# A semaphore and a turning job of their own for two weight rows of a hybrid decoder kernel

## The chip, the cores and the metric

The kernel runs on one core of one Trainium2 chip. The metric is the device time of one execution in microseconds, as the median of several runs; a smaller time is better. Engines are called PE (TensorE matmul), PEld (its weight load), DVE (VectorE), ACT (ScalarE), POOL (GpSimd) and SP (SyncE).

## What is computed

One step of a two-layer decoder trunk for 256 prompt rows and 8 sample rows that share all weights (width 1024, all in 32-bit floats). Ahead of the layers, keys and values are made of 256 memory rows for both layers. That is the part that matters here:

```python
def rmsnorm(x, g):
    y = xf * lax.rsqrt(jnp.mean(xf * xf, axis=-1, keepdims=True) + RMS_EPS)
    return (y * g.astype(jnp.float32)).astype(x.dtype)

def memory_kv(mem, g, w_k, w_v):
    mn = rmsnorm(mem, g)
    k = (mn @ w_k).reshape(b, m, XATTN_HEADS, XATTN_HEAD_DIM)
    v = (mn @ w_v).reshape(b, m, XATTN_HEADS, XATTN_HEAD_DIM)
    return k, v

for i in range(DEPTH):
    k, v = memory_kv(mem_prompt, norm_mem[i], w_xk[i], w_xv[i])
```

Then come layer 0 (a chunked spatial-gating mixer, cross-attention over the memory, a dense SwiGLU), layer 1 (a convolution mixer, cross-attention, eight SwiGLU experts of which each row takes two) and a last norm. The last norm of the result and the experts' outputs make up most of the time.

## The kernel before

All engine programs are written by hand, each engine's instructions in one fixed order, with semaphores between them. The dense weights come in 1 MB pieces (`PIECES`), in the order of their use; the first four are the key weights of layer 0 (stage `k0`), then the value weights (`v0`), then the mixer. SP loads piece n into one of six `raw` places and waits, from piece 6 on, until DVE is done with piece n-6. ACT rounds a piece to `whi` (line 1137), DVE makes the rest `wlo` (line 1532), and PE multiplies hi by hi, hi by lo and lo by hi (lines 698 to 700, 48 matmuls a piece).

Everything else that PE writes to PSUM runs through "jobs": a table `AUX` numbers them, job n uses bank 4 + n mod 4, PE waits in `aux()` until job n-4 has been copied out (`aux_free`), and says with `aux_ready` that a job is done. The jobs are numbered in the order in which PE does them, which is the order of the list at line 153.

The small weights (norm gains, layer-norm rows, the 31 convolution taps: 44 rows of 1024) come as `rows`: ACT issues nine DMAs at line 1191, the first of which is `norm_mem`, and three for the taps at line 1195. They lie with channels along the free axis; PE turns them (job `vec`, line 722), and DVE copies the result to `vecs` (line 1668), whose columns are then per-channel scales.

The start of the kernel runs like this. DVE sums the squares of the memory rows (line 1659), ACT takes the root (line 1198), DVE inverts it (line 1662) and makes two diagonal tiles `spread` (line 1666). PE turns the rows in job `vec`, and then turns and scales the memory rows by `spread` in four jobs `mem_t` (line 737). ACT scales them by the gain to `mh` (line 1203), DVE makes the rest `ml` (line 1674), and PE begins the first key piece, with a wait for each of its eight `ml` slices. After that piece PE turns the input rows `x_in` in eight jobs `x_t`, which DVE copies to `hT` (line 1546), and the mixer's spatial weights `ws_in`, and goes on with the other three key pieces.

Of the kernel before, what the change touches and what calls it, by code (L numbers as in the profile page):

```python
# [12 lines left out]
P = 128  # L13
D = 1024
KT = D // P
# [22 lines left out]
PC = 256  # L38


(V_MIX, V_XATT, V_FFN, V_MEM, V_ALNG, V_ALNB, V_BDW, V_BLNG, V_BLNB, V_DW) = (0, 2, 4, 6, 8, 9, 10, 11, 12, 13)
NV = V_DW + TAPS

PE_CONV = (5, 6, 7)
# [104 lines left out]
AUX, _n = {}, 0  # L149
_ATT = [("rms_xatt", 1), ("q_bc", 12), ("scores_l", 2), ("q_bd", 4), ("scores_r", 2), ("s_t", 1), ("p_t", 4), ("ps_t", 1),  # L150
        ("o_t", 4), ("s_o", 2), ("os_t", 1)]
for _name, _count in (
    [("vec", 1), ("mem_t", 4), ("x_t", 8), ("ws_t", 2), ("ws_0", 1), ("rms_mix0", 1), ("k_tok0", 4), ("ln_a0", 1), ("ln_b0", 1),
     ("v_smp", 2), ("v_tok", 4), ("mixed", 4)] + [(n + "0", c) for n, c in _ATT]
    + [("rms_ffn0", 1), ("rms_mix1", 1), ("state_t", 4), ("pconv", len(PE_CONV)), ("ln_a1", 1), ("k_tok1", 4), ("ln_b1", 1), ("c_tok", 4)]
    + [(n + "1", c) for n, c in _ATT] + [("ya", 3), ("route", 1), ("yb", 3), ("pos", 2)]
):
    AUX[_name] = _n
    _n += _count
# [42 lines left out]
def build_step(nc, ctx, a, out):  # L202
# [12 lines left out]
    def sem(name):  # L215
        return ctx.enter_context(nc.semaphore(name))
# [5 lines left out]
    vecs = at("vecs", [P, KT, NV], F32)  # L222
# [26 lines left out]
    rows = at("rows", [P, 3, P], F32, e_off + 37376)  # L249
# [77 lines left out]
    aux_ready = sem("aux_ready")  # L327
# [3 lines left out]
        sem(n) for n in ("x_done", "xn_done", "xh_done", "xoh_done", "osh_done", "mh_done", "m_done", "sq_done"))  # L331
    consts, ld_x, ld_rows, ld_ws, ld_misc, ld_state, ld_wr, ld_grow = (
        sem(n) for n in ("consts", "ld_x", "ld_rows", "ld_ws", "ld_misc", "ld_state", "ld_wr", "ld_grow"))
    ld_mem = [sem(f"ld_mem{m}") for m in range(2)]
    kv_in = [sem(f"kv{i}_in") for i in range(3)]
    mem_sum, mem_root, mem_n, ws_masked, kst_out, vm_out, stored, eps_set = (
# [92 lines left out]
    def job_out(name, j=0):  # L429

        n = job_no(name, j)
        return aux_free[n % 4], n // 4 + 1

    def job_bank(name, j=0):
        return bank[4 + job_no(name, j) % 4]
# [228 lines left out]
    def _(pe):  # L664
        def aux(name, j=0):

            n = job_no(name, j)
            if n >= 4:
                pe.wait_ge(aux_free[n % 4], n // 4)
            return bank[4 + n % 4]  # L670

        def product(stage, count, hi, lo, ready=None, tokens_stationary=False, start=0, post=None):

            for n in range(FIRST[stage] + start, FIRST[stage] + start + count):
                _, k0, nk, _, opens, closes = PIECES[n]
                g = GROUP[n]
                pe.wait_ge(lo_done, n + 1)
                for o in range(2):
                    b = 2 * (g % 2) + o
                    if opens and g >= 2:  # L680
                        pe.wait_ge(evac[b], g // 2)
                    for k in range(nk):
                        if ready is not None and n == FIRST[stage] and o == 0:
                            pe.wait_ge(ready[0], ready[1] + k + 1)
                        w_hi = whi[:, n % SPLIT, k * PC:(k + 1) * PC]
                        w_lo = wlo[:, n % SPLIT, k * PC:(k + 1) * PC]
                        first, last = opens and k == 0, closes and k == nk - 1
                        if tokens_stationary:
                            x_hi, x_lo = hi[:, k0 + k, o * P:(o + 1) * P], lo[:, k0 + k, o * P:(o + 1) * P]
                            y = bank[b][:, 0:PC]  # L690
                            pe.matmul(y, x_hi, w_hi, start=first, stop=False)
                            pe.matmul(y, x_hi, w_lo, start=False, stop=False)
                            mm = pe.matmul(y, x_lo, w_hi, start=False, stop=last)
                        else:
                            x_hi, x_lo = hi[:, k0 + k, :], lo[:, k0 + k, :]
                            y = bank[b][:, 0:hi.shape[2]]
                            cols = slice(o * P, (o + 1) * P)
                            pe.matmul(y, w_hi[:, cols], x_hi, start=first, stop=False)  # L698
                            pe.matmul(y, w_hi[:, cols], x_lo, start=False, stop=False)  # L699
                            mm = pe.matmul(y, w_lo[:, cols], x_hi, start=False, stop=last)  # L700
                    if o == 0 and closes:
                        mm.then_inc(tile0_done, 1)
                mm.then_inc(piece_done, 1)
                if post is not None:
                    post(n)
# [15 lines left out]
        def turn(dst, src, rows_):  # L721
            return pe.transpose(dst, src, ident[0:rows_, 0:rows_])  # L722

        pe.wait_ge(consts, 2)
        pe.wait_ge(ld_rows, 16 * 12)
        y = aux("vec")
        for t in range(3):
            n_rows = min(P, NV * KT - t * P)
            mm = turn(y[:, t * P:t * P + n_rows], rows[0:n_rows, t, :], n_rows)
        mm.then_inc(aux_ready, 1)  # L730
        pe.wait_ge(mem_n, 2)
        for j in range(4):
            y = aux("mem_t", j)
            for kk in range(2):
                for m in range(2):
                    k = 2 * j + kk
                    mm = pe.matmul(y[:, kk * MEM + m * P:kk * MEM + (m + 1) * P], mem_in[:, m, k * P:(k + 1) * P],
                                   spread[:, m, :], start=(kk == 0 and m == 0), stop=True, skip_group_check=True)
            mm.then_inc(aux_ready, 1)
        product("k0", 1, mh[:, :, :], ml[:, :, :], (m_done, 0))  # L740
        pe.wait_ge(ld_x, 32)
        for k in range(KT):
            y = aux("x_t", k)
# [4 lines left out]
        for j in range(2):  # L748
            y = aux("ws_t", j)
            for gg in range(4):  # L750
                mm = turn(y[:, gg * P:(gg + 1) * P], ws_in[:, 4 * j + gg, :], P)
# [40 lines left out]
        for j in range(2):  # L792
            y = aux("v_smp", j)
            for kk in range(4):
                mm = turn(y[0:TS, kk * P:(kk + 1) * P], vT[:, 4 * j + kk, TP:T], P)
            mm.then_inc(aux_ready, 1)
        for j in range(4):
            y = aux("v_tok", j)
            c, half = j // 2, j % 2
            for kk in range(4):  # L800
                mm = turn(y[:, kk * P:(kk + 1) * P], vT[:, 4 * half + kk, c * CHUNK:(c + 1) * CHUNK], P)
# [3 lines left out]
        for j in range(4):  # L805
            y = aux("mixed", j)
# [102 lines left out]
        for j in range(4):  # L909
            y = aux("state_t", j)  # L910
# [10 lines left out]
        for j in range(4):  # L921
            y = aux("c_tok", j)
# [45 lines left out]
        y = aux("pos", 0)  # L968
# [155 lines left out]
    def _(act):  # L1124
# [53 lines left out]
            pieces(stage, count - 1, post, start=1)  # L1178

        def memory_hi(i, dst):  # L1180
            act.wait_ge(*job_out("vec"))
            act.wait_ge(*job_out("mem_t", 3))
            for k in range(KT):
                act.activation(dst[:, k, 0:MEM], memT[:, k, :], ACT.Copy, scale=vecs[:, k, V_MEM + i:V_MEM + i + 1])\
                    .then_inc(mh_done, 1)


        for v0, n, name in ((V_MEM, 2, "norm_mem"), (V_MIX, 2, "norm_mix"), (V_XATT, 2, "norm_xattn"), (V_FFN, 2, "norm_ffn"),
                            (V_ALNG, 1, "a_ln_g"), (V_ALNB, 1, "a_ln_b"), (V_BDW, 1, "b_b_dw"), (V_BLNG, 1, "b_ln_g"),
                            (V_BLNB, 1, "b_ln_b")):  # L1190
            act.dma_start(rows[v0 * KT:(v0 + n) * KT, 0, :], a[name].rearrange("v (k p) -> (v k) p", p=P)).then_inc(ld_rows, 16)
        for t in range(3):
            j0, j1 = max(0, 16 * t - V_DW), min(TAPS, 16 * (t + 1) - V_DW)
            r = (V_DW + j0 - 16 * t) * KT
# [2 lines left out]
        act.wait_ge(eps_set, 1)  # L1197
        act.activation(small[:, 4:6], small[:, 2:4], ACT.Sqrt, bias=eps_r, scale=1.0 / D).then_inc(mem_root, 1)
        split(0)
        act.wait_ge(*job_out("vec"))  # L1200
        for k in range(KT):
            act.wait_ge(aux_ready, AUX["mem_t"] + k // 2 + 1)
            act.activation(mh[:, k, :], job_bank("mem_t", k // 2)[:, (k % 2) * MEM:(k % 2 + 1) * MEM], ACT.Copy,
# [317 lines left out]
    def _(dve):  # L1521
# [6 lines left out]
        def split(n):  # L1528

            dve.wait_ge(hi_done, n + 1)  # L1530
            w = width(n)
            dve.tensor_tensor(wlo[:, n % SPLIT, 0:w], raw[:, n % RAW, 0:w], whi[:, n % SPLIT, 0:w].bitcast(F32),  # L1532
                              ALU.subtract).then_inc(lo_done, 1)
# [123 lines left out]
        for m in range(2):  # L1657
            dve.wait_ge(ld_mem[m], 16)
            dve.tensor_tensor_reduce(sq[:, :, :].rearrange("p k t -> p (k t)")[:, m * D:(m + 1) * D], mem_in[:, m, :],
                                     mem_in[:, m, :], 1.0, 0.0, ALU.mult, ALU.add, small[:, 2 + m:3 + m]).then_inc(mem_sum, 1)  # L1660
        dve.wait_ge(mem_root, 1)
        own(dve.reciprocal(small[:, 6:8], small[:, 4:6]))
        own.settle()
        dve.wait_ge(consts, 2)
        for m in range(2):
            dve.tensor_scalar(spread[:, m, :], ident[:, :], small[:, 6 + m:7 + m], None, ALU.mult).then_inc(mem_n, 1)
        dve.wait_ge(aux_ready, AUX["vec"] + 1)
        dve.tensor_copy(vecs[:, :, :].rearrange("p k v -> p v k"), job_bank("vec")[:, 0:NV * KT].rearrange("p (v k) -> p v k", k=KT))\
            .then_inc(job_out("vec")[0], 1)
        split(0)  # L1670
        dve.wait_ge(*job_out("vec"))
        for k in range(KT):
            dve.wait_ge(mh_done, 2 * (k // 2) + 2)
            dve.scalar_tensor_tensor(out=ml[:, k, :], in0=job_bank("mem_t", k // 2)[:, (k % 2) * MEM:(k % 2 + 1) * MEM],
                                     scalar=vecs[:, k, V_MEM:V_MEM + 1], in1=mh[:, k, :].bitcast(F32), op0=ALU.mult,
                                     op1=ALU.subtract).then_inc(m_done, 1)
        split(1)
        for k in range(KT):
            job_copy("x_t", k, hT[:, k, :], P, T)
        dve.wait_ge(mem_sum, 2)  # L1680
# [512 lines left out]
```

## Time and profile before

| | us |
|---|---|
| median of three runs (1782.38, 1780.69, 1782.11) | 1782.11 |
| profiled execution: span from its first to its last instruction | 1778.5 |
| median less span: what lies around the span | 3.6 |
| PE busy in the span | 1696.1 |

The span is read from one execution; no separate total is given for it, so the median less the span is taken for what lies around it. The three runs lie within 1.7 us.

### The profile page before, as it was taken

What the parts mean: (1) busy time and instruction counts of PE and PEld (TensorE: products, weight loads), DVE (VectorE), ACT (ScalarE), POOL (GpSimd) and SP (SyncE); (2) the same over time, 40 slices, a digit from 0 to 9 for tenths busy, and PEclk for the clock granted to TensorE, in tenths of its full rate; (3) what the DMA queues carried; (4) which work ended last, traced back from release to release, by engine and by line L of the source; (5) the groups of instructions that cost most, each with busy time, mean ns of one, the idle gap of its engine ahead of it and who ended that gap; (6) DMA issues with size and microseconds to landing.
All of it is one profiled execution on the core that took longest, in us unless ns stands there. A gap on an engine that the chain in (4) does not pass through costs nothing.

```text
span 1778.5 us, 23527 instructions
## 1 busy us (share of the span) xinstructions
PE 1696.1 (95%) x9542; PEld 1458.2 (82%) x9542; DVE 1403.3 (79%) x1632; ACT 1110.5 (62%) x1163; POOL 90.6 (5%) x94
## 2 busy tenths in 40 slices
PE   7998989999999889879999999999999999999997
PEld 6988659999998787578888888888888888888875
DVE  6566856665579968447888988888889889888897
ACT  4543654443444457537777777777777777777775
POOL 1000110000001011100001000000010000000000
PEclk9999999999999999879999999999999999999999
DMA  9645854655652357448999999999999999999993
GB/s 328 221 144 178 286 190 154 190 171 172 221 169 95 123 189 269 169 143 306 374 369 380 375 372 384 369 378 381 368 379 377 369 386 371 376 383 370 377 384 142
DMA packets 286375, 505.92 MB, mean 284 GB/s; under 512 B 8294, under 2 KB 100806, under 8 KB 285716
## 3 DMA queue, kind: packets, MB, share of 16 engines
q1 hardware_dynamic: 271904, 449.41, 71.5%
q0 software_dynamic: 13856, 54.75, 8.4%
q8 instruction: 78, 1.28, 0.3%
q14 instruction: 37, 0.30, 0.0%
q10 hardware_dynamic: 500, 0.18, 0.0%
HBM read 491.93 MB, written 13.33 MB: 284 GB/s over the span
## 4 chain that ended last, share of the span: by engine, by line
PE 87%; DVE 9%; ACT 2%; issue 1%; DMA 1%; ACTq 0%; DVEq 0%; POOLq 0%
PE bank L1068 17%; PE bank L1070 17%; PE bank L1069 17%; PE bank L698 8%; PE bank L699 8%; PE bank L700 8%; DVE cv L1874 4%; PE bank L722 3%; DVE wlo L1532 1%; PE bank L714 1%; PE bank L829 1%; PE bank L886 1%; PE bank L878 1%; DVE kv L1739 1%; DVE wlo L1986 1%
## 5 line engine op out<-in xcount | busy, mean ns | idle before, releaser
L1986 DVE TENSOR_TENSOR wlo<-raw,whi 128x2048 fp32r<-128x2048 f32 x333 | 762.0, 2289 | 110.1 <-ACT whi L1430 109.1
L1430 ACT ACTIVATE whi<-raw 128x2048 fp32r<-128x2048 f32 x333 | 638.5, 1918 | 210.3 <-PE bank L1070 210.3
L1068 PE MATMUL bank<-whi,xeh 128*128 128x512 f32 x896 | 361.4, 403 | 1.8 <-DVE wlo L1986 1.2
L1070 PE MATMUL bank<-whi,xel 128*128 128x512 f32 x896 | 352.4, 393 | 0.0
L1069 PE MATMUL bank<-wlo,xeh 128*128 128x512 f32 x896 | 349.6, 390 | 0.0
L698 PE MATMUL bank<-xh,whi 128*128 128x264 f32 (+1 forms) x1056 | 307.1, 291 | 15.0 <-DVE xl L1603 8.0
L1532 DVE TENSOR_TENSOR wlo<-raw,whi 128x2048 fp32r<-128x2048 f32 (+1 forms) x93 | 211.7, 2276 | 126.4 <-ACT whi L1137 125.9
L699 PE MATMUL bank<-xl,whi 128*128 128x264 f32 (+1 forms) x1056 | 301.3, 285 | 0.0
L700 PE MATMUL bank<-xh,wlo 128*128 128x264 f32 (+1 forms) x1056 | 301.1, 285 | 0.0
L1137 ACT ACTIVATE whi<-raw 128x2048 fp32r<-128x2048 f32 (+1 forms) x93 | 175.8, 1890 | 138.4 <-PE bank L700 137.2
L698 PEld LDWEIGHTS bank<-xh,whi 128*128 128x128 f32 x1056 | 200.9, 190 | 17.7 <-issue 17.2
L699 PEld LDWEIGHTS bank<-xl,whi 128*128 128x128 f32 x1056 | 201.1, 190 | 1.2 <-issue 1.0
L1070 PEld LDWEIGHTS bank<-whi,xel 128*128 128x128 f32 x896 | 168.9, 189 | 39.1
L700 PEld LDWEIGHTS bank<-xh,wlo 128*128 128x128 f32 x1056 | 200.1, 189 | 0.0
L1068 PEld LDWEIGHTS bank<-whi,xeh 128*128 128x128 f32 x896 | 169.6, 189 | 34.8 <-DVE wlo L1986 2.8
L1069 PEld LDWEIGHTS bank<-wlo,xeh 128*128 128x128 f32 x896 | 169.2, 189 | 33.8
L1068 PE MATMUL bank<-whi,hTh 128*128 128x512 f32 x448 | 177.0, 395 | 0.0
L1070 PE MATMUL bank<-whi,hTl 128*128 128x512 f32 x448 | 175.7, 392 | 0.0
L1069 PE MATMUL bank<-wlo,hTh 128*128 128x512 f32 x448 | 174.3, 389 | 0.0
L1070 PEld LDWEIGHTS bank<-whi,hTl 128*128 128x128 f32 x448 | 84.2, 188 | 19.6
L1069 PEld LDWEIGHTS bank<-wlo,hTh 128*128 128x128 f32 x448 | 84.2, 188 | 18.3
L1068 PEld LDWEIGHTS bank<-whi,hTh 128*128 128x128 f32 x448 | 84.5, 189 | 17.5 <-issue 0.8
(324 smaller groups left out, 1872.6 us busy)
## 6 DMA issues: line engine op xcount, KB each, us to landing
raw<-in_moe_w_gate SPq DMA_DIRECT2D x112, 1024.0 KB, 6.2
raw<-in_moe_w_up SPq DMA_DIRECT2D x112, 1024.0 KB, 6.4
raw<-in_moe_w_down SPq DMA_DIRECT2D x112, 1024.0 KB, 6.5
kv<-in_cache_mem_k POOLq DMA_DIRECT2D x16, 1024.0 KB, 6.2
raw<-in_b_w_pw SPq DMA_DIRECT2D x12, 1024.0 KB, 5.2
raw<-in_ffn_w_gate SPq DMA_DIRECT2D x11, 1024.0 KB, 5.4
raw<-in_ffn_w_up SPq DMA_DIRECT2D x11, 1024.0 KB, 5.3
raw<-in_w_xk SPq DMA_DIRECT2D x8, 1024.0 KB, 8.7
```

Source lines behind the costliest of these rows:

```text
L698: pe.matmul(y, w_hi[:, cols], x_hi, start=first, stop=False)
L699: pe.matmul(y, w_hi[:, cols], x_lo, start=False, stop=False)
L700: mm = pe.matmul(y, w_lo[:, cols], x_hi, start=False, stop=last)
L722: return pe.transpose(dst, src, ident[0:rows_, 0:rows_])
L1068: pe.matmul(y[:, :], x_hi, w_hi, start=starts, stop=False)
L1069: pe.matmul(y[:, :], x_hi, w_lo, start=False, stop=False)
L1070: mm = pe.matmul(y[:, :], x_lo, w_hi, start=False, stop=stops)
L1137: act.activation(whi[:, n % SPLIT, 0:w], raw[:, n % RAW, 0:w], ACT.Copy).then_inc(hi_done, 1)
L1430: act.activation(whi[:, n % SPLIT, :], raw[:, n % RAW, :], ACT.Copy).then_inc(hi_done, 1)
L1532: dve.tensor_tensor(wlo[:, n % SPLIT, 0:w], raw[:, n % RAW, 0:w], whi[:, n % SPLIT, 0:w].bitcast(F32), ALU.subtract).then_inc(lo_done, 1)
L1874: own(dve.scalar_tensor_tensor(out=cv[:, k, 0:TP], in0=ce[:, k, j:j + TP], scalar=w, in1=cv[:, k, 0:TP], op0=ALU.mult, op1=ALU.add))
L1986: dve.tensor_tensor(wlo[:, n % SPLIT, :], raw[:, n % RAW, :], whi[:, n % SPLIT, :].bitcast(F32), ALU.subtract).then_inc(lo_done, 1)
```

## The change

`norm_mem` gets its own semaphore `ld_gain`, and the places of the rows are renumbered so that its two rows (16 rows of 128) are the first of `rows`. PE begins with a job `gain` that turns only these 16 rows and waits only for their load. The job `vec`, which turns all 44 rows as before, now stands behind the first key piece and ahead of `x_t`; it waits for the eleven other loads. DVE copies the two gains to `vecs` ahead of the inverse root, and the other 42 columns behind the second piece's `wlo`. `memory_hi`, the first `mh` and the first `ml` wait for `gain` where they waited for `vec`. POOL's load of `bsb` still waits for `vec`, since it overwrites `rows`.

```diff
-(V_MIX, V_XATT, V_FFN, V_MEM, V_ALNG, V_ALNB, V_BDW, V_BLNG, V_BLNB, V_DW) = (0, 2, 4, 6, 8, 9, 10, 11, 12, 13)
+(V_MEM, V_MIX, V_XATT, V_FFN, V_ALNG, V_ALNB, V_BDW, V_BLNG, V_BLNB, V_DW) = (0, 2, 4, 6, 8, 9, 10, 11, 12, 13)
...
-    [("vec", 1), ("mem_t", 4), ("x_t", 8), ("ws_t", 2), ("ws_0", 1), ("rms_mix0", 1), ("k_tok0", 4), ("ln_a0", 1), ("ln_b0", 1),
+    [("gain", 1), ("mem_t", 4), ("vec", 1), ("x_t", 8), ("ws_t", 2), ("ws_0", 1), ("rms_mix0", 1), ("k_tok0", 4), ("ln_a0", 1), ("ln_b0", 1),
...
         pe.wait_ge(consts, 2)
-        pe.wait_ge(ld_rows, 16 * 12)
-        y = aux("vec")
-        for t in range(3):
-            n_rows = min(P, NV * KT - t * P)
-            mm = turn(y[:, t * P:t * P + n_rows], rows[0:n_rows, t, :], n_rows)
-        mm.then_inc(aux_ready, 1)
+        pe.wait_ge(ld_gain, 16)
+        turn(aux("gain")[:, 0:2 * KT], rows[0:2 * KT, 0, :], 2 * KT).then_inc(aux_ready, 1)
         pe.wait_ge(mem_n, 2)
...
         product("k0", 1, mh[:, :, :], ml[:, :, :], (m_done, 0))
+        pe.wait_ge(ld_gain, 16)
+        pe.wait_ge(ld_rows, 16 * 11)
+        y = aux("vec")
+        for t in range(3):
+            n_rows = min(P, NV * KT - t * P)
+            mm = turn(y[:, t * P:t * P + n_rows], rows[0:n_rows, t, :], n_rows)
+        mm.then_inc(aux_ready, 1)
         pe.wait_ge(ld_x, 32)
...
-            act.dma_start(rows[v0 * KT:(v0 + n) * KT, 0, :], a[name].rearrange("v (k p) -> (v k) p", p=P)).then_inc(ld_rows, 16)
+            act.dma_start(rows[v0 * KT:(v0 + n) * KT, 0, :], a[name].rearrange("v (k p) -> (v k) p", p=P))\
+                .then_inc(ld_gain if v0 == V_MEM else ld_rows, 16)
...
         split(0)
-        act.wait_ge(*job_out("vec"))
+        act.wait_ge(*job_out("gain"))
...
+        dve.wait_ge(aux_ready, AUX["gain"] + 1)
+        dve.tensor_copy(vecs[:, :, V_MEM:V_MEM + 2].rearrange("p k v -> p v k"),
+                        job_bank("gain")[:, 0:2 * KT].rearrange("p (v k) -> p v k", k=KT)).then_inc(job_out("gain")[0], 1)
         dve.wait_ge(mem_root, 1)
...
-        dve.wait_ge(aux_ready, AUX["vec"] + 1)
-        dve.tensor_copy(vecs[:, :, :].rearrange("p k v -> p v k"), job_bank("vec")[:, 0:NV * KT].rearrange("p (v k) -> p v k", k=KT))\
-            .then_inc(job_out("vec")[0], 1)
         split(0)
-        dve.wait_ge(*job_out("vec"))
+        dve.wait_ge(*job_out("gain"))
...
         split(1)
+        dve.wait_ge(aux_ready, AUX["vec"] + 1)
+        dve.tensor_copy(vecs[:, :, 2:NV].rearrange("p k v -> p v k"),
+                        job_bank("vec")[:, 2 * KT:NV * KT].rearrange("p (v k) -> p v k", k=KT)).then_inc(job_out("vec")[0], 1)
```

How instructions move on PE is seen at two places. At PE's start, before (line, operation, output and inputs, shape):

```order
L722 MATMUL bank<-ident,rows 128x128 x2
L722 MATMUL bank<-ident,rows 128x96
L737 MATMUL bank<-spread,mem_in 128x128 x16
L698 MATMUL bank<-mh,whi 128x256
L699 MATMUL bank<-ml,whi 128x256
```

PE's start in the changed kernel, where lines 723, 734, 699 and 700 are the former 722, 737, 698 and 699:

```order
L723 MATMUL bank<-ident,rows 128x16
L734 MATMUL bank<-spread,mem_in 128x128 x16
L699 MATMUL bank<-mh,whi 128x256
L700 MATMUL bank<-ml,whi 128x256
L701 MATMUL bank<-mh,wlo 128x256
```

One turn of 16 rows stands where the three large turns stood, and these now come behind the first key piece. There the changed PE program has, with the last matmul of the piece first:

```order
L701 MATMUL bank<-mh,wlo 128x256
L723 MATMUL bank<-ident,rows 128x128 x2
L723 MATMUL bank<-ident,rows 128x96
L723 MATMUL bank<-ident,x_in 128x128 x2
L723 MATMUL bank<-ident,x_in 128x8
```

On DVE, from the inverse root to the copies of the turned input, the program before is:

```order
L1662 RECIPROCAL small<-small 128x2
L1666 TENSOR_SCALAR spread<-ident,small 128x128 x2
L1668 COPY vecs<-bank 128x44x8
L1532 TENSOR_TENSOR wlo<-raw,whi 128x2048
L1674 SCALAR_TENSOR_TENSOR ml<-bank,vecs,mh 128x256 x8
L1532 TENSOR_TENSOR wlo<-raw,whi 128x2048
L1546 COPY hT<-bank 128x264 x8
```

The same stretch of DVE in the changed kernel (each line number five higher in the helpers, and eight higher from the inverse root to `spread`):

```order
L1667 COPY vecs<-bank 128x2x8
L1670 RECIPROCAL small<-small 128x2
L1674 TENSOR_SCALAR spread<-ident,small 128x128 x2
L1537 TENSOR_TENSOR wlo<-raw,whi 128x2048
L1679 SCALAR_TENSOR_TENSOR ml<-bank,vecs,mh 128x256 x8
L1537 TENSOR_TENSOR wlo<-raw,whi 128x2048
L1684 COPY vecs<-bank 128x42x8
L1551 COPY hT<-bank 128x264 x8
```

The small copy moved ahead of the inverse root, and the large one from ahead of the first `wlo` to behind the second.

## Rows read from the trace of the kernel before

**Rows 1.** The page: span, PE's busy time, the chain that ended last.

```profile
span 1778.5 us, 23527 instructions
...
PE 1696.1 (95%) x9542; PEld 1458.2 (82%) x9542; DVE 1403.3 (79%) x1632; ACT 1110.5 (62%) x1163; POOL 90.6 (5%) x94
...
PE 87%; DVE 9%; ACT 2%; issue 1%; DMA 1%; ACTq 0%; DVEq 0%; POOLq 0%
```

**Rows 2.** Waits of PE over the run: us in total, times, longest.

```profile
PE bank L722 <- DMA rows<-in_b_w_dw: 12.3, 1, 12.3
```

**Rows 3.** The chain that ended last, its first 30 us: start, us, what.

```profile
5.87 6.26 DMA rows<-in_b_w_dw
```

**Rows 4.** PE in order of time: start us, length us, line, tiles, count.

```profile
12.26 0.82 PE L722 MATMUL bank<-ident,rows 128*128 128x128 f32 x3 [12.26 <-DMA rows<-in_b_w_dw]
12.88 5.56 PE L737 MATMUL bank<-spread,mem_in 128*128 128x128 f32 x32
18.19 0.36 PE L698 MATMUL bank<-mh,whi 128*128 128x256 f32 x1
...
23.81 0.28 PE L700 MATMUL bank<-mh,wlo 128*128 128x256 f32 x1
...
23.93 4.20 PE L722 MATMUL bank<-ident,x_in 128*128 128x128 f32 x24
...
28.06 1.09 PE L722 MATMUL bank<-ident,ws_in 128*128 128x128 f32 x8
```

**Rows 5.** DVE in order of time, from the inverse root to the input copies.

```profile
8.04 0.17 DVE L1662 RECIPROCAL small<-small 128x2 f32<-128x2 f32 x1 [0.70 <-ACT small L1198]
8.24 0.48 DVE L1666 TENSOR_SCALAR spread<-ident,small 128x128 f32<-128x128 f32 x2
13.12 0.79 DVE L1668 COPY vecs<-bank 128x352 f32<-128x352 f32 x1 [4.40 <-PE bank L722]
13.75 2.28 DVE L1532 TENSOR_TENSOR wlo<-raw,whi 128x2048 fp32r<-128x2048 f32 x1
...
15.95 0.86 DVE L1674 SCALAR_TENSOR_TENSOR ml<-bank,vecs,mh 128x256 fp32r<-128x256 f32 x2
17.46 2.76 DVE L1674 SCALAR_TENSOR_TENSOR ml<-bank,vecs,mh 128x256 fp32r<-128x256 f32 x6 [0.65 <-ACT mh L1203]
21.15 2.29 DVE L1532 TENSOR_TENSOR wlo<-raw,whi 128x2048 fp32r<-128x2048 f32 x1 [0.93 <-ACT whi L1137]
24.50 0.43 DVE L1546 COPY hT<-bank 128x264 f32<-128x264 f32 x1 [1.06 <-PE bank L722]
```

**Rows 6.** ACT in order of time, its work for the first key piece.

```profile
9.19 1.91 ACT L1137 ACTIVATE whi<-raw 128x2048 fp32r<-128x2048 f32 x1 [1.19 <-DMA raw<-in_w_xk]
14.94 0.84 ACT L1203 ACTIVATE mh<-bank,vecs 128x256 fp32r<-128x256 f32 x2 [3.84 <-PE bank L737]
...
21.01 2.05 ACT L1151 ACTIVATE memT<-bank 128x512 f32<-128x512 f32 x4
```

**Rows 7.** Packets and MB of ACT's DMA queue, to 3.85 and to 12.2 us.

```profile
q10 hardware_dynamic: 32, 0.01, 3.1%
...
q10 hardware_dynamic: 500, 0.18, 6.9%
```

**Rows 8.** Line 737 on PE, 12.8 to 16.3 and 16.7 to 18.3 us: ns min/median/max.

```profile
L737 PE MATMUL bank<-spread,mem_in x16: 421/422/471, 12.9 to 16.1; 128*128 128x128 f32 x16
...
L737 PE MATMUL bank<-spread,mem_in x16: 275/276/421, 16.3 to 18.2; 128*128 128x128 f32 x16
```

**Rows 9.** Stretch 12 to 24 us: busy times, granted clock, DMA share, GB/s.

```profile
12.00:24.00 12.00, 11.74 (x84) 11.77 (x85) 8.61 (x11) 8.04 (x14) 0.72 (x1) 1.00 1.08 351
```

**Rows 10.** The second key piece's load, issued at 2.2 to 2.8: us to landing.

```profile
raw<-in_w_xk SPq DMA_DIRECT2D x1, 1024.0 KB, 10.4
```

**Rows 11.** POOL's first load, which waits for the input rows too.

```profile
16.25 0.72 POOL L511 DMA_DIRECT2D bsb<-in_a_b_s  x1 [14.70 <-DMA x_in<-in_x_sample]
```

**Rows 12.** Waits of SP's load queue over the run.

```profile
SPq L455 <- DVE wlo L1532: 600.2, 83, 51.9
```

More of the change, by code:

```diff
@@ L333, in build_step @@
         sem(n) for n in ("consts", "ld_x", "ld_rows", "ld_ws", "ld_misc", "ld_state", "ld_wr", "ld_grow"))
+    ld_gain = sem("ld_gain")
     ld_mem = [sem(f"ld_mem{m}") for m in range(2)]
@@ L1199, in _ @@
         split(0)
-        act.wait_ge(*job_out("vec"))
+        act.wait_ge(*job_out("gain"))
         for k in range(KT):
```

## The prediction

> **What bounds the kernel now.** I read the page first. PE is busy for 1696.1 of 1778.5 us and holds 87% of the chain that ended last [rows 1], so time taken from PE's path early in the kernel should come off the end, unless something on a clock of its own stands in between. Then I read the list of waits for PE alone: its longest single wait of the whole run is the first one, 12.3 us, for the DMA of the convolution taps into `rows` [rows 2]. The chain of the first 30 us names the same load: 6.26 us from 5.87 us on [rows 3]. In PE's order of time the reader is to see what hangs on it: the three turns of the rows begin at 12.26, the memory turns at 12.88, the first key piece at 18.19, its last matmul at 23.81, the input turns at 23.93, and from there PE has no gap that matters in this stage [rows 4].
>
> The order of time of DVE shows that the memory turns could have begun sooner. Their other operand, `spread`, is done at 8.24 + 0.48 = 8.72 us [rows 5]. PE stands from 8.72 to 12.26 only for rows of which the first key piece needs two.
>
> **The load of the two rows.** `norm_mem` is the first of ACT's DMAs. ACT's DMA queue has moved 32 packets by 3.85 us and 500 by 12.2 us [rows 7]; 32 is 16 rows and 16 short packets besides, which fits the first DMA and no more. So I take it to land before 5 us. The trace shows no landing of its own for it: the bounds are 3.85 us (all 32 packets just moved) and 12.2 us (it lands with the last). The price is nothing up to about 7 us, since DVE and PE are then still without work for it.
>
> **The gain job.** PE's turn of 16 rows and DVE's copy of 16 columns are in no row of before. For the turn the nearest is 0.82 us for three large ones [rows 4]; PE is idle then, so its price is nothing. For the copy the bounds are nothing and 0.79 us, the time of the 352-column copy [rows 5]; the 264-column one takes 0.43 us, and I take 0.2. DVE has 0.70 us idle just ahead of its inverse root, waiting for ACT [rows 5], which hides it; if it took the whole 0.79 us, `spread` would be 0.1 us late.
>
> **The memory turns.** The first one should start near 9.0 us: `spread` at 8.72, and some 0.3 us to hand over, an estimate. How long the 32 take hangs on PE's pace. Before, the first 16 take 422 ns each and start between 12.9 and 16.1, 15 steps of 0.21 us; the later ones take 276 ns [rows 8], and at 12 to 24 us the table of stretches gives a granted clock of 1.00 throughout, by which it would be 2.4 GHz [rows 9]. By its pace PE runs the first 16 as at the lower level, 1.2 GHz, and the rest as at the higher. Ahead of the change stood three row turns and 16 or 17 memory turns without a pause. The 16 later ones start between 16.3 and 18.2 with the change in their first step, 0.12 us each. In the new order PE does one small turn, idles, and starts at 9.0. I take it that again 20 turns are slow, now all of them memory turns: 4.2 us, and 12 fast ones take 1.4: they end at 14.6, and the first key piece can start there and not at 18.19, **3.6 us sooner**.
>
> **What else the first key piece waits for.** ACT's `whi` of it starts at 9.19, when its load lands, and takes 1.91 us [rows 6]: 11.10, unchanged. DVE's `wlo` stood behind the `vecs` copy and started at 13.75; now it can start at 11.15 and ends at 13.4 (2.28 us [rows 5]). Then come eight `ml`, two in 0.86 us [rows 5], 0.43 each at most: 16.9 for the last. ACT's eight `mh`, two in 0.84 us [rows 6], follow PE's turns in pairs; the last ends about 1 us after the last turn, 15.7. PE needs `ml` number 8 only after seven steps of three matmuls. The piece takes 18.19 to 23.81, 5.62 us for 47 steps, 0.12 each, so 14.6 + 7 x 0.36 = 17.1. DVE is just ahead of PE, and the piece ends 3.6 us sooner, at 20.2.
>
> **The moved turns.** They now stand on PE's path. Eight turns of 128 rows for the spatial weights take 1.09 us [rows 4], 0.14 each, so I take 0.4 for three. The bounds are 0.3 and 0.82, the whole of line 722 at the slow pace [rows 4]. They need the bank of the first memory job, which ACT frees by the first of four `memT` copies, 2.05 us together [rows 6]. Ahead of that ACT makes the second `whi`, of the piece that lands at about 2.3 + 10.4 = 12.7 [rows 10]: 15.7 + 1.9 + 0.5 = 18.1, before 20.2. All rows landed at 12.13, 5.87 + 6.26 [rows 3]; the input rows by 16.25 [rows 11]. DVE's large copy, about 0.76 us (42 columns of 44), finds its second `wlo` done: the last `ml` at 16.9 and 2.29 us [rows 5] give 19.2. It holds back the first two input copies; one of those takes 0.43 [rows 5], eight turns take 4.20 [rows 4], 0.525 each, so DVE has caught up with the third. Nothing is late behind it. POOL's `bsb` load goes from 16.25 to about 22 and is not needed before the mixer.
>
> **The sum.** 3.6 - 0.4 = 3.2 us sooner from the input turns on. I let it all through: the loads from piece 6 on wait for DVE's `wlo` (83 waits, 600.2 us in total [rows 12]), so they move with the work, and no other engine has a time of its own. Span 1778.5 - 3.2 = 1775.3; with 3.6 us around it as now, **1778.9 us**. The profiled span stands 3.6 under the median of runs that lie between 1780.69 and 1782.38.
>
> The Trainium skill, page "TensorE: Matmul & The Clock Gate", section "What's actually happening", says that the number of slow matmuls at a kernel's start varies from run to run of the same kernel. One trace cannot show that. By that rule the gain would not be 3.2 us in each run but lie between the 2.1 and the 3.4 us of the next part; by the trace alone it is 3.2.
>
> **The rivals.**
> *The pace changes late.* If all 32 memory turns go at 0.21 us, they end at 9.0 + 6.7 = 15.7, 2.5 us sooner than 18.19; less 0.4, the gain is 2.1: 1780.0. For it speaks that one trace gives one time of change and that the single small turn does nothing to bring it on. The other way, with an early change, DVE bounds: `ml` 8 at 16.9, then 26 steps of 0.12 to the last matmul at 20.0, 3.8 us under 23.81; a gain of 3.4 after the turns, or 3.5 with their lower bound: 1778.6.
> *The rows land together.* If `norm_mem` lands only near 12.1, PE starts its memory turns at about 12.5 instead of 12.88 and pays 0.4 for the turns later: 1782.1, no change. Against it stand the 32 packets by 3.85 us.
> *Slower: PE stops at the moved turns.* They wait for a bank that ACT frees behind the second piece's `whi`. If ACT is late, PE stands with its input turns behind it, and DVE and the squares behind those. It breaks even where the bank comes free 3.2 us late, at 23.4, which wants the second `whi` to start at 21.0; before it was free to copy at 21.01 [rows 6]. At 25 us the time is 1783.7, and it would be slower by more than 0.2% from 27 us on. Against it: the piece lands at 12.7 [rows 10], and ACT's work ahead of it is earlier by 3 us.
>
> **How the numbers follow.** About 0.2%, 3.56 us, is what a measurement of this kernel can tell from no change, and the forecast lies just inside it. Chances: the forecast 0.66, the late change 0.20, rows together or another gate in place of the load 0.09, slower 0.05. In the forecast's own case (1778.6 to 1779.6) rather more than half of the runs' medians would fall short of 1778.55, or lie over it by their own scatter of some 0.8 us: 0.34 of the 0.66 counts as faster, and 0.04 from gains that I did not see. That gives faster 0.38, same 0.57, slower 0.05. The range goes from the largest gain, 3.5, and the scatter of 0.8 under the lowest run (1780.69 - 3.5 - 0.8 = 1776.4) to a gain of 0.9, between late change and no change: 1781.2.
>
> **What the new profile would show.** Right: PE's gain turn before 6 us, memory turns from 9.0, the first key piece from 14 to 15 us, no wait of PE at the moved turns, the input turns near 20.7. Wrong: a PE wait for the `gain` load or for the moved job's bank; the first `ml` or the first `wlo` as what PE waits for at the key piece for long; all memory turns at 422 ns; or the input turns early by 3.2 us and the end of the span not.

## The result, and the profile after

The changed kernel takes 1777.01 us (median of 12 runs, 1773.64 to 1777.58); before, measured beside it, takes 1780.92 (12 runs, 1777.22 to 1783.75). The ratio is 0.9974 with a 95% interval of 0.9966 to 0.9981: 4.6 us by the ratio, 3.9 by the medians, where 3.2 was forecast. Two later measurements of the same pair gave 0.9982 (0.9974 to 0.9991) and 0.9979 (0.9970 to 0.9988); the mean of the three is 0.9978, 3.9 us. (A ratio is the time over that of the kernel before, measured beside it.) The profiled execution took 1777.43 us with a span of 1775.7, so 1.7 us lie around the span, not 3.6.

PE in order of time in the changed kernel (start us, length us, line, tiles, count):

```profile
3.89 0.25 PE L723 MATMUL bank<-ident,rows 16*128 16x16 f32 x1 [3.89 <-DMA rows<-in_norm_mem]
8.81 6.62 PE L734 MATMUL bank<-spread,mem_in 128*128 128x128 f32 x32 [4.67 <-DVE spread L1674]
15.19 0.37 PE L699 MATMUL bank<-mh,whi 128*128 128x256 f32 x1
...
20.73 0.46 PE L723 MATMUL bank<-ident,rows 128*128 128x128 f32 x3
21.03 4.20 PE L723 MATMUL bank<-ident,x_in 128*128 128x128 f32 x24
```

Against [rows 4]: the rows' two gains landed before 3.9 us, PE now waits for `spread`, the memory turns start at 8.81 and not at 12.88, the key piece at 15.19 and not at 18.19, and the input turns at 21.03 and not at 23.93. The memory turns themselves became longer, 6.62 us for 5.56. They are 16 matmuls, and each leaves two records in the trace; the "32 turns" of the prediction are these 32 records. The line's table up to 14.5 us says why they took longer (ns min/median/max; compare [rows 8]): the first 26 records are slow ones, where before it was 17.

```profile
L734 PE MATMUL bank<-spread,mem_in x26: 421/421/579, 8.8 to 14.3; 128*128 128x128 f32 x26
```

DVE from the gain's copy to the large copy, against [rows 5]:

```profile
7.33 0.18 DVE L1667 COPY vecs<-bank 128x16 f32<-128x16 f32 x1
8.07 0.17 DVE L1670 RECIPROCAL small<-small 128x2 f32<-128x2 f32 x1 [0.57 <-ACT small L1203]
8.28 0.48 DVE L1674 TENSOR_SCALAR spread<-ident,small 128x128 f32<-128x128 f32 x2
11.22 2.29 DVE L1537 TENSOR_TENSOR wlo<-raw,whi 128x2048 fp32r<-128x2048 f32 x1 [2.46 <-ACT whi L1141]
13.43 2.66 DVE L1679 SCALAR_TENSOR_TENSOR ml<-bank,vecs,mh 128x256 fp32r<-128x256 f32 x6
16.34 0.88 DVE L1679 SCALAR_TENSOR_TENSOR ml<-bank,vecs,mh 128x256 fp32r<-128x256 f32 x2 [0.25 <-ACT mh L1208]
18.15 2.29 DVE L1537 TENSOR_TENSOR wlo<-raw,whi 128x2048 fp32r<-128x2048 f32 x1 [0.93 <-ACT whi L1141]
21.23 0.77 DVE L1684 COPY vecs<-bank 128x336 f32<-128x336 f32 x1 [0.79 <-PE bank L723]
```

The small copy costs 0.18 us in a hole where DVE still waits 0.57 us for ACT. `wlo` starts at 11.22, and the last `ml` ends at 17.22, where the forecast had 11.15 and 16.9. On ACT, the copies that free the job banks come in time (first of four from 18.0; the moved turns need it at 20.7):

```profile
16.20 1.92 ACT L1141 ACTIVATE whi<-raw 128x2048 fp32r<-128x2048 f32 x1
18.00 2.06 ACT L1155 ACTIVATE memT<-bank 128x512 f32<-128x512 f32 x4
```

So the start did what it was to do, and the two profiled spans differ by 2.8 us, close to the 2.9 at the input turns. What the start does not explain is why the timed gain is larger.

### The profile page after: what moved, and what is told of

It reads as the page before. It is cut to its first block, busy times and chain, and to the rows that moved or that the text cites. A ratio compares the mean times of both kernels' runs of the same rounds, so it can differ in the third digit from the quotient of the medians.

```text
span 1775.7 us, 23531 instructions
## 1 busy us (share of the span) xinstructions
PE 1697.3 (96%) x9543; PEld 1458.5 (82%) x9543; DVE 1403.0 (79%) x1633; ACT 1110.6 (63%) x1163; POOL 90.7 (5%) x94
## 3 DMA queue, kind: packets, MB, share of 16 engines
HBM read 491.93 MB, written 13.33 MB: 285 GB/s over the span
## 4 chain that ended last, share of the span: by engine, by line
PE 86%; DVE 10%; ACT 2%; issue 1%; DMA 1%; ACTq 0%; DVEq 0%; POOLq 0%
PE bank L1072 17%; PE bank L1074 17%; PE bank L1073 17%; PE bank L699 8%; PE bank L700 8%; PE bank L701 8%; DVE cv L1882 4%; PE bank L723 3%; DVE wlo L1537 1%; PE bank L715 1%; PE bank L833 1%; PE bank L882 1%; PE bank L890 1%; DVE kv L1747 1%; DVE wlo L1994 1%
```

## The experiments

**Both kernels again, unchanged.** They test whether the start alone gains and the rest scatters, or whether the change moved work out of one slow stretch.

> The kernel before, unchanged, timed against itself. Two theories of why the change gained 3.9 us by medians (0.9974 as a ratio, which is 4.6 us) where 3.2 us was forecast and the two profiled spans differ by 2.8. Theory A: the start gives about 3 us in every run, and the rest is scatter of the stretches in which the granted clock is at half further on, which move from run to run in any kernel. Then this ratio is 1.000, the runs of this one kernel lie some 5 us apart, and the long ones have the lower mean clock. Theory B: the stretches at half clock sit at the same places in each run of one kernel, and the change moved the work out of one of them. Then the runs of this kernel lie within 1 us, and its trace has the half-clock stretches where the first trace of before had them: 139.5 to 146.3, 716 to 727 and 785 to 802 us.

> The changed kernel, unchanged, on another run. Theory A (start 3 us, the rest scatter): the ratio comes nearer to the start's own share, 0.9982 to 0.9984, and its trace shows the input turns 2.5 to 3.5 us sooner than before, with other half-clock stretches than the first trace of the changed kernel. Theory B (a stretch at half clock avoided in each run): 0.9974 again, and the stretch at 717 to 727 us at full clock, as in the first trace of the changed kernel.

Before against itself: 0.9999 (0.9991 to 1.0008), eleven runs from 1779.23 us, at a mean granted clock of 0.985, to 1782.99 at 0.982. The granted clock is the share of TensorE's full clock that the profile shows as granted: 1.00 is 2.4 GHz, and in a half-clock stretch it is at 1.2. The changed kernel: 0.9982, runs from 1775.84 to 1780.46; the input turns of the two traces are 1.9 us apart (22.77 and 20.89), where 2.5 to 3.5 was expected. The half-clock stretches come in the same parts of the kernel, but not with the same extent in each run. The two rows below are the windows view of 700 to 730 us, in the first trace of before and then in its second; the granted clock is the third figure from the end (0.77 and 0.94), ahead of the DMA share and GB/s:

```profile
700.00:730.00 30.00, 23.24 (x80) 17.27 (x80) 18.47 (x71) 17.75 (x48) 4.28 (x6) 0.77 0.78 291
```

```profile
700.00:730.00 30.00, 22.50 (x95) 16.95 (x94) 21.50 (x86) 20.10 (x57) 5.16 (x7) 0.94 0.87 320
```

The prediction of a fixed stretch that the change avoids (theory B) falls: of the five traces of before in the table further down, four have 0.77 in this stretch and one 0.94; the five of the changed kernel have 0.89, 0.89, 0.83, 0.77 and 0.94. And the runs of before lie 3.8 us apart, not 1.

**The moved turns alone.** PE's first job waits for all loads again, the rest of the change stays:

```diff
         pe.wait_ge(ld_gain, 16)
+        pe.wait_ge(ld_rows, 16 * 11)
         turn(aux("gain")[:, 0:2 * KT], rows[0:2 * KT, 0, :], 2 * KT).then_inc(aux_ready, 1)
```

> The moved turns alone: the large job stays behind the first key piece, but PE's first job waits for all twelve loads, as before. Both theories of the start: memory turns at about 12.5 us and not 12.88, the first key piece from 17.8, the moved turns 0.3 to 0.4 us later on, so the input turns at 23.8 where before had 23.9: ratio 1.000 within 0.001. If the gain came from the moved order or the copies on DVE and not from the earlier start, it would stay at 0.9974 to 0.998.

1.0005 (0.9996 to 1.0013). The ratio is as expected, the start is not: the input turns begin at 24.86 us, and the memory turns at 13.33. DVE shows the reason:

```profile
12.51 0.19 DVE L1668 COPY vecs<-bank 128x16 f32<-128x16 f32 x1 [4.90 <-PE bank L723]
12.60 0.15 DVE L1671 RECIPROCAL small<-small 128x2 f32<-128x2 f32 x1
12.79 0.48 DVE L1675 TENSOR_SCALAR spread<-ident,small 128x128 f32<-128x128 f32 x2
```

The gain's copy stands ahead of the inverse root on DVE, so a late gain holds `spread` too. In the changed kernel this order is free only because the load lands early. A second edit moves the copy behind `spread` as well:

```diff
-        dve.wait_ge(aux_ready, AUX["gain"] + 1)
-        dve.tensor_copy(vecs[:, :, V_MEM:V_MEM + 2].rearrange("p k v -> p v k"),
...
         dve.wait_ge(mem_root, 1)
...
             dve.tensor_scalar(spread[:, m, :], ident[:, :], small[:, 6 + m:7 + m], None, ALU.mult).then_inc(mem_n, 1)
+        dve.wait_ge(aux_ready, AUX["gain"] + 1)
+        dve.tensor_copy(vecs[:, :, V_MEM:V_MEM + 2].rearrange("p k v -> p v k"),
...
```

> Once more the moved turns alone: PE's first job waits for all twelve loads, and DVE copies the two gains only behind spread, so that spread is not held by them as it was in the first attempt (memory turns at 13.33 us there). Memory turns from 12.5, first key piece from 17.2 to 18.0 by the pace of the turns, input turns 22.9 to 23.9 us: ratio 1.000 within 0.001. If the moved order itself gains, 0.998.

0.9996 (0.9987 to 1.0005): no change. The memory turns start at 12.19 and 28 of the 32 records are slow, so the key piece starts late and the input turns at 24.57:

```profile
12.19 6.77 PE L735 MATMUL bank<-spread,mem_in 128*128 128x128 f32 x32
18.72 0.37 PE L699 MATMUL bank<-mh,whi 128*128 128x256 f32 x1
```

The moved order by itself gains nothing: without the earlier start the change is worth nothing in time.

**The large job ahead of the first key piece.** PE's order alone is changed, and `product("k0", ...)` stands behind the three turns:

```diff
-        product("k0", 1, mh[:, :, :], ml[:, :, :], (m_done, 0))
         pe.wait_ge(ld_gain, 16)
         pe.wait_ge(ld_rows, 16 * 11)
         y = aux("vec")
...
         mm.then_inc(aux_ready, 1)
+        product("k0", 1, mh[:, :, :], ml[:, :, :], (m_done, 0))
```

> The changed kernel with the large turning job just ahead of the first key piece and not behind it. If the moved turns can stand anywhere at 0.3 us, this is as fast as the changed kernel, 0.9975 to 0.9982. If the bank of the first memory job is what counts (the rival on the slower side), PE stops from about 15.2 us, after the memory turns, until ACT has made the second whi and the first memT copy, about 18.6 us in the trace of the changed kernel; the key piece then starts at 19.0 us where before had 18.2, and the input turns at 24.6: ratio 1.000 to 1.001, the whole gain lost.

1.0013 (1.0004 to 1.0022), slower than before. PE stops for the job bank, as the rival on the slower side has it:

```profile
8.72 5.69 PE L734 MATMUL bank<-spread,mem_in 128*128 128x128 f32 x32 [4.72 <-DVE spread L1674]
17.72 0.49 PE L723 MATMUL bank<-ident,rows 128*128 128x128 f32 x3 [3.31 <-ACT memT L1155]
17.99 0.37 PE L699 MATMUL bank<-mh,whi 128*128 128x256 f32 x1
```

The place of the moved turns is therefore part of the gain: three turns of 0.49 us cost 3.31 us of waiting there. The traced start is no later than before (input turns at 23.54, where 24.6 was expected), though the kernel is slower by 2.3 us. Its eleven runs have a mean granted clock of 0.981, those of before beside it 0.983, so part of the slowness comes with the clock. And the traced execution, 1780.98 us, was the fastest of eleven with a median of 1785.16, so the others' starts are not seen.

**PE at full pace in the start.** Matmuls on constants, whose result nothing reads, are added while PE waits, to the changed kernel (11, ahead of the wait for `spread`) and to before (34, ahead of the wait for the rows). In the changed kernel:

```diff
+        for _ in range(WARM):
+            pe.matmul(bank[3][:, 0:P], ones[:, :], ident[:, :], start=True, stop=True)
         pe.wait_ge(mem_n, 2)
```

> The changed kernel with 11 further matmuls of 128x128 on constants between the gain turn and the memory turns, whose result nothing reads; PE is busy from 3.9 to about 8.7 us. If PE's pace in the memory turns is a term of the start, as forecast, they now go at full pace: 32 in 3.6 us, from 8.9 to about 12.5, and DVE's ml becomes what the first key piece waits for: it starts near 13.9 and its last matmul near 20.0, 0.6 us sooner than in the changed kernel (20.6): ratio to before lower than the changed kernel's by 0.0003 to 0.0005. If the pace is set by something else than PE's own work, the turns keep 421 ns each up to 14.5 us and nothing is gained.

> The kernel before with 34 further matmuls of 128x128 on constants while PE waits for the rows, whose result nothing reads. The memory turns then go at full pace, 12.6 to 16.1 us; DVE's ml follow its wlo, which ends at 16.0, and end at 19.4, and the input turns start at 22.6. With the changed kernel's warm counterpart at 19.98 this is the gain of the change with the pace out of it: 2.6 us. Ratio to before 0.9990 to 1.0000. If the start's pace had no part in the input turns' start, they would stay at 23.9.

In the changed kernel so filled the memory turns take 3.84 us and PE then waits for DVE, as forecast for an early change of pace:

```profile
8.69 3.84 PE L737 MATMUL bank<-spread,mem_in 128*128 128x128 f32 x32 [0.56 <-DVE spread L1677]
13.83 0.36 PE L700 MATMUL bank<-mh,whi 128*128 128x256 f32 x1 [1.31 <-DVE ml L1682]
...
19.98 1.32 PE L724 MATMUL bank<-ident,x_in 128*128 128x128 f32 x7
```

and in before:

```profile
12.27 3.76 PE L740 MATMUL bank<-spread,mem_in 128*128 128x128 f32 x32
...
21.87 1.32 PE L723 MATMUL bank<-ident,x_in 128*128 128x128 f32 x7
```

No record of the turns is slow now, at most 377 ns in the one and 299 in the other: PE's own work ahead of them sets their pace. At full pace the change is worth 21.87 - 19.98 = 1.9 us at the input turns, not the 2.6 expected: before, too, became faster than I had it (21.9, not 22.6). In time: 0.9983 (0.9973 to 0.9992) for the changed kernel so filled, no more than without; 0.9985 (0.9974 to 0.9996) for before, a larger gain than the 0.9990 to 1.0000 expected. The 0.9 us that the changed kernel's start gained is within the scatter, and so is the pair: the two ratios differ by 0.4 us with some 2.6 on either side, which does not tell 1.9 us from nothing.

**The later waits filled too.** On top of the filled start, 18 such matmuls stand where PE waits for the first expert's tokens, in both kernels; then, in the changed kernel alone, 14 more in each attention, ahead of the turns of the softmax's output. The two edits, as they stand in the changed kernel:

```diff
             indices(ps, 0, first=opens)
+            if opens:
+                for _ in range(FILL):
+                    pe.matmul(bank[3][:, 0:P], ones[:, :], ident[:, :], start=True, stop=True)
             tokens_turned(ps, 0, 0)
...
             mm.then_inc(aux_ready, 1)
+            for _ in range(FILL_P):
+                pe.matmul(bank[3][:, 0:P], ones[:, :], ident[:, :], start=True, stop=True)
             for j in range(4):
```

> The changed kernel with the warm start and 18 further matmuls of 128x128 on constants where PE waits some 6.6 us for the first expert's tokens (784 to 791 us), whose result nothing reads. If the stretch at half clock from 776 to 800 us costs what its rows say (14 expert matmuls at 0.43 us and not at 0.23), the experts' first piece goes at full clock and the kernel gains 2.5 to 3 us over its counterpart without the filling: ratio to before 0.9960 to 0.9970, mean clock 0.986 or more, and runs that lie closer together. If the half clock there is not brought on by PE's waiting, the ratio is as without the filling, 0.998.

> The kernel before with both fillings: matmuls on constants while PE waits for the rows, and while it waits for the first expert's tokens. Its pair with the same fillings in the changed kernel reached 0.9962. With the pace out of the start the change is worth what the input turns show, 21.86 us here and about 20.1 there: 1.7 to 1.9 us, so 0.9971 to 0.9974 here. If the change gains 3 to 4 us whatever PE's pace, this is 0.9980 to 0.9985.

> The changed kernel with both fillings and 14 further matmuls on constants in each attention, where PE waits 4.4 us for the scaled scores. If the half-clock stretches at 212 to 226 and 704 to 727 us come of that wait and cost half their matmul time, 1 to 3 us come off, 0.9945 to 0.9958, with a mean clock of 0.987 or more; if the matmuls themselves hold up the turns behind them at half pace, 14 x 0.43 = 6.0 us against 4.4 us of wait, it is as without them, 0.996 to 0.997.

In this order: 0.9962 (0.9949 to 0.9975), 0.9988 (0.9979 to 0.9998) and 0.9950 (0.9937 to 0.9964, median 1770.39 us; five runs, as in the first). The first expert's first matmuls took 0.63 us each in the changed kernel's first trace and take 0.39 to 0.40 here. From 765 to 805 us the granted clock is 0.79 in both kernels with this filling, 0.66 to 0.74 in the ten traces without. The row of the changed kernel, and that of the kernel with the expert filling:

```profile
794.24 0.63 PE L1073 MATMUL bank<-wlo,xeh 128*128 128x512 f32 x1
```

```profile
786.65 6.82 PE L1108 MATMUL bank<-ident,ones 128*128 128x128 f32 x36
...
795.74 0.40 PE L1077 MATMUL bank<-wlo,xeh 128*128 128x512 f32 x1
```

With the attentions filled as well, the stretch from 700 to 730 us shows a granted clock of 1.00, where the ten traces of the two unfilled kernels have 0.77 to 0.94:

```profile
700.00:730.00 30.00, 24.77 (x116) 16.22 (x115) 21.03 (x72) 20.63 (x57) 5.20 (x8) 1.00 0.84 304
```

That last kernel beats both: 0.9950 against before, 10.3 us by the medians measured together (1780.70). At the waits that were filled, the half-clock stretches became shorter or went, as far as one trace of each kernel shows: there they are a cost of PE's waits. Where nothing was filled the clock stayed as it was (120 to 150 us: 0.89, as in eight of the ten traces). The pair with equal fillings, 0.9962 and 0.9988, differs by 4.6 us with some 2.9 on either side; the starts of the two traces (21.96 and 20.28) differ by 1.7. The expected 0.9971 to 0.9974 for before was missed, and 0.9988 is nearer to the 0.9980 to 0.9985 that stood for a gain of 3 to 4 us at any pace; the pair is too rough to say more.

**Starts and the rest, once more.** Both kernels unchanged, two more measurements and four more traced executions.

> The kernel before, unchanged, for one more start in a trace and for the size of the gain. Ratio 1.000. The input turns start anywhere from 22.7 to 25 us, by when PE's pace doubles: 22.77 and 23.93 so far, with 10 and 17 slow memory turns.

> The changed kernel, unchanged, for the same. Theory A, refined: the start is worth 2 to 4 us by the run, because a late doubling of PE's pace delays the input turns before by 0.1 us a slow turn, and in the changed kernel only as far as DVE's ml are not later still; so the input turns start between 20.0 and 21.6 us and the ratio is 0.9975 to 0.9984, 3 to 4.4 us. The forecast's 3.2 us alone for every run would be 0.9982.

> The kernel before, one more traced execution. Three traces so far: the input turns at 23.93, 22.77 and 24.16 us, and 1756.0 us from there to the end of the span on average. If the start holds the whole gain, more starts of this kernel lie later (up to 25 us) and the mean of its starts goes up towards 24.5; if the rest holds a part of it, the part behind the input turns stays above that of the changed kernel by 1 us or more.

> The changed kernel, one more traced execution. Three traces so far: the input turns at 21.03, 20.89 and 21.01, each with 26 or 27 slow memory turns, and 1756.0 us from there on average. If the start holds the whole gain, some starts come with an earlier doubling of the pace, at 20.0 to 20.6; if the rest holds a part of it, the part behind the input turns falls under 1755 on average.

> As the other look at the kernel before: input turns between 22.7 and 25 us, 1753 to 1760 us from there on.

> As the other look at the changed kernel: input turns between 20.0 and 21.6 us, 1753 to 1760 us from there on.

1.0003 (0.9994 to 1.0012) and 0.9979 (0.9970 to 0.9988). Slow turns are records over 380 ns; the rest is the span less the start of the input turns.

| trace | slow turns of 32 | input turns, us | rest, us | span, us |
|---|---|---|---|---|
| before, 1st | 17 | 23.93 | 1754.6 | 1778.5 |
| before, 2nd | 10 | 22.77 | 1757.2 | 1780.0 |
| before, 3rd | 21 | 24.17 | 1756.3 | 1780.5 |
| before, 4th | 14 | 23.24 | 1755.8 | 1779.0 |
| before, 5th | 25 | 24.68 | 1755.4 | 1780.1 |
| changed, 1st | 26 | 21.03 | 1754.7 | 1775.7 |
| changed, 2nd | 26 | 20.89 | 1753.2 | 1774.1 |
| changed, 3rd | 27 | 21.01 | 1760.0 | 1781.0 |
| changed, 4th | 21 | 20.71 | 1755.2 | 1775.9 |
| changed, 5th | 24 | 20.80 | 1756.4 | 1777.2 |

Two rows show the ends for before, the second trace and the third:

```profile
12.64 4.82 PE L737 MATMUL bank<-spread,mem_in 128*128 128x128 f32 x32
```

```profile
12.71 5.96 PE L737 MATMUL bank<-spread,mem_in 128*128 128x128 f32 x32
```

The input turns start at 23.76 us on average before and at 20.89 in the changed kernel: **2.9 us**, from 1.7 to 4.0 by the pair. Behind them the lead stays whole for a long while: PE's sums over `sq` for the mixer's layer norm (line 714, 715 in the changed kernel) begin 94.0 us behind the input turns in each of the ten traces. The rows of the two first traces:

```profile
117.93 3.72 PE L714 MATMUL bank<-sq,ones 128*128 128x264 f32 x16
```

```profile
115.03 3.72 PE L715 MATMUL bank<-sq,ones 128*128 128x264 f32 x16
```

The traces part later, with the half-clock stretches. The third trace of the changed kernel has the same start as the first and is 5.3 us longer: its clock from 205 to 262 us was 0.88, in the first 0.94, which is some 3.4 us of it (an estimate: 0.06 of 57 us).

```profile
205.00:262.00 57.00, 46.72 (x190) 29.54 (x190) 33.33 (x112) 31.03 (x78) 9.52 (x13) 0.88 0.65 232
```

```profile
205.00:262.00 57.00, 48.03 (x218) 31.07 (x217) 35.96 (x116) 31.48 (x78) 9.62 (x13) 0.94 0.65 233
```

The whole rest takes 1755.9 us on average in both kernels. This does not show that the start holds the whole gain, since the five traces of the changed kernel had the lower mean clock, 0.982 on average and before 0.983. In the timed runs of before that list a clock the mean time is 1782.2, 1781.2 and 1779.9 us at mean clocks of 0.982, 0.983 and 0.984 (24, 58 and 17 runs), some 1.2 us for 0.001, so at an equal clock the changed kernel's rest would be shorter by about 1 us (an estimate). The timed runs say the same: at a mean clock of 0.983 the 14 timed runs of the changed kernel average 1777.5 us and those of before 1781.2, a gain of 3.7.

What stays open: the timed runs gain 3.9 us, 3.7 at an equal clock, and the traced starts 2.9. Of the readings that the expectations gave, neither came out: the mean start of before did not move towards 24.5, and the rests did not part by 1 us. With a rest that runs from 1753.2 to 1760.0 and starts of before that lie 1.9 us apart, five traces of a kernel do not tell 1 us, and the timed runs that have no trace show no start.

## Why the prediction was wrong

- **The load and the gain job: right.** The gain turn began at 3.89 us, DVE's copy took 0.18 us (0.2 forecast) in the hole named for it, and the memory turns started at 8.81 (9.0).
- **The memory turns: too short.** I took 20 slow turns of 32 and an end at 14.6; the five traces of the changed kernel have 21 to 27, and in the first the key piece starts at 15.19, 3.0 us sooner and not 3.6. That was one count read from one start of before, in which it is anything from 10 to 25. The Trainium skill, page "TensorE: Matmul & The Clock Gate", section "What's actually happening", says that the number of slow matmuls at a kernel's start varies from run to run of the same kernel; the traces agree, with those counts. The 2.1 to 3.4 us that the prediction gave for this let the count vary in the changed kernel alone; by the pairs of traces it is 1.7 to 4.0.
- **The moved turns: nearly right.** 0.30 us from their start to that of the input turns (20.73 to 21.03), 0.4 forecast, with no wait; ahead of the key piece they waited 3.31. The input turns came 2.9 us sooner and not 2.7, since the key piece itself took 0.2 us less than in the first trace of before.
- **One to one to the end: right for the first 94 us behind the input turns, not settled beyond.** Up to there all ten traces agree. The whole rest is 1755.9 us on average for both kernels, but it scatters by 7 us from trace to trace and its clock was not equal, which one trace of before could not show.
- **The size of the gain in the sum: this is the step that failed.** The sum's 3.2 us was set just inside the 0.2%, and "within 0.2%" got 0.57. Timed, the gain is 3.9 us: 0.9974 (0.9966 to 0.9981) is clear of no change, so the kernel is faster. Against the line at 0.9980 the runs decide nothing, since the interval crosses it and the later 0.9982 and 0.9979 lie on both sides; which side a measurement falls on is in part luck. The start is not where the forecast fell short, as the traces show 2.9 us there and not 3.2. About 1 us of the timed gain stood in no term of the sum; a difference in the clock makes some 0.2 of it (3.7 at an equal clock), and for the remainder the cause stays open.
- **The base and the scatter: off.** Three runs gave 1782.11, twelve 1780.92, which is 1.2 of the 1.9 us between the forecast 1778.9 and the measured 1777.0; the other 0.7 is the gain. I took the runs' scatter as 0.8 us from those three; twelve lie 6.5 us apart. And the 3.6 us around the span set a span of one execution against a median of others; in executions that have both it is 1.7 to 1.9. This did not move the forecast, which is 1782.1 less 3.2 either way.
- **The rivals.** The late change of pace was given 2.1 us, with the key piece 2.5 us sooner. The changed kernel came near to it in its turns, 26 of 32 slow, and its 3.0 us lies halfway between this rival and the forecast. Over the five traces before had late changes too, up to 25 of 32, so the difference kept its size. That the turns would stop PE came true only where they were put ahead of the key piece.

## What to carry to other kernels

Split a wait for many loads by what its first user needs, and put the rest where its resource, here a PSUM bank, is sure to be free: three turns cost 0.3 us behind the key piece and 3.3 us of waiting ahead of it. When an effect is about as large as the scatter of runs, take the base and the scatter from many runs and the start from several traces before setting a chance on either side of a line, and compare runs at an equal mean clock. Where PE waits for microseconds in the middle of dense work, look at the granted clock behind the wait: work on constants in the wait can be worth more than the change itself.

## What the hardware showed that I had not expected

PE's waits cost more than their own length: with matmuls on constants in three kinds of waits the changed kernel went from 0.9979 to 0.9950 (measured together, 1776.97 and 1770.39 us), with a mean granted clock of 0.988 in place of 0.983. At some 1.2 us for 0.001, as above, that is about 6 of the 6.6 us (an estimate). The half-clock stretches come in the same parts of the kernel in all ten traces (a granted clock of 0.66 to 0.74 from 765 to 805 us, 0.77 to 0.89 from 630 to 645), but their extent differs between runs of one kernel, and with it the time: 1777.22 to 1783.75 us for before in twelve runs.

The changed kernel's start is also steadier: its input turns lie within 0.3 us in five traces, those of before within 1.9.
